# Single-chunk loads up to chunk 179 and for the last seven whole chunks of the weight stream

### What does this kernel compute?

```python
proj = x @ w_in                        # z, xbc, dt, q, k, v, ga, gb
xbc = silu(causal_depthwise_conv(xbc, conv_w, conv_b))
y = ssd_chunked(xs * ..., dt, a, bm, cm)          # Mamba-2 SSD branch
y_ssd = rms_norm(y * silu(z)) * ssd_norm_w
y_att = sliding_window_sink_attention(q, k, v, sinks)
merged = sigmoid(ga) * (y_ssd @ w_pa) + sigmoid(gb) * (y_att @ w_pb)
x = layer_norm(ALPHA * x + merged @ w_o)
gate, up = split(x @ w_gu)
x = layer_norm(ALPHA * x + (silu(gate) * up) @ w_down)
```

### What was edited?

The range in which each load holds one chunk ends at a fixed number, 180, in place of that of the last tall chunk (165). With that, pairs begin at chunk 180, which lies in slot 0 of the ring; chunk 165 lies in slot 5. At the end of the stream the last 10 chunks (seven whole ones and the three pieces) are loaded one by one, before the last 4. What is computed, and the order of the chunks, stay as they are; the layout of the weights in memory follows from the plan.

```diff
 LANDINGS = 12
 ALONE = 6
+LONE = 180
+LONE_END = 7
 TUPLES = 6
...
     total = len(cols)
-    mixer = max(c for kind, c, t, details in chunk_steps if kind == "tall")
-    lone = set(range(mixer)) | set(range(total - len(LAST_COLS) - 1, total))
+    lone = set(range(LONE)) | set(range(total - len(LAST_COLS) - LONE_END, total))
     loads, held, chunk, at, begin = [], [], 0, 0, 0
```

### What did one profiled run look like?

The page is one execution under the profiler, slowest core; times in us unless marked ns, Lnnn a source line. Parts: engine busy times, 40 slices in busy tenths (PEclk is TensorE's granted clock), DMA queues, the critical chain, the costliest instruction groups (busy, mean ns, idle before and its releaser), DMA issues.

```text
span 969.6 us, 10850 instructions; the slowest of 8 cores (6.7 to 969.6 us)
## 1 busy us (share of the span) xinstructions
PE 863.8 (89%) x4546; PEld 458.7 (47%) x4546; DVE 328.5 (34%) x525; ACT 239.4 (25%) x343; POOL 68.2 (7%) x138
## 2 busy tenths in 40 slices
PE   6899989999999999997999988889777877787776
PEld 4656656666666666655666633323222222332222
DVE  3667338367463573552755521010000000000001
ACT  4534225345253454341433210011000000000000
POOL 1000000100000000000000000000000000000000
PEclk9999999999999999999999999989999999999999
DMA  8989988888988899989688789999999999999995
GB/s 343 422 348 371 332 318 332 345 317 320 348 342 321 308 339 347 337 311 349 234 326 332 270 356 424 427 428 399 428 429 429 425 431 427 425 431 427 428 429 212
DMA packets 37439, 353.08 MB, mean 364 GB/s; under 512 B 4168, under 2 KB 4168, under 8 KB 5648
## 3 DMA queue, kind: packets, MB, share of 16 engines
q1 hardware_dynamic: 19728, 180.64, 46.1%
q0 software_dynamic: 17648, 171.71, 45.0%
q10 hardware_dynamic: 16, 0.05, 0.0%
HBM read 351.86 MB, written 0.52 MB: 363 GB/s over the span
## 4 chain that ended last, share of the span: by engine, by line
PE 59%; DMA 38%; DVE 1%; issue 1%; SPq 1%; ACT 1%; DVEq 0%; ACTq 0%
DMA ring_sb<-weights 38%; PE wide_ps L614 28%; PE tall_ps L654 16%; PE tall_ps L656 8%; PE tall_ps L674 2%; PE turn_ps L573 1%; PE turn_ps L727 1%; DVE w_lo_sb L1084 1%; ACT w_hi_sb L826 0%; PE y_ps L753 0%; PE turn_ps L805 0%; PE turn_ps L785 0%; PE turn_ps L734 0%; PE turn_ps L771 0%; PE tall_ps L699 0%
## 5 line engine op out<-in xcount | busy, mean ns | idle before, releaser
L654 PE MATMUL tall_ps<-x_hl_sb,w_hi_sb 128*128 128x512 f32 x640 | 235.1, 409 | 9.8 <-DVE w_lo_sb L1084 9.8
L614 PE MATMUL wide_ps<-ring_sb,x_t_sb 128*64 128x512 f32 (+1 forms) x768 | 161.6, 567 | 39.7 <-DMA ring_sb<-weights 38.3
L656 PE MATMUL tall_ps<-x_hl_sb,w_lo_sb 128*128 128x256 f32 x640 | 181.3, 283 | 0.0
L1084 DVE TENSOR_TENSOR w_lo_sb<-ring_sb,w_hi_sb 128x1024 fp32r<-128x1024 f32 (+1 forms) x98 | 116.5, 1213 | 139.1 <-ACT w_hi_sb L826 138.4
L654 PEld LDWEIGHTS tall_ps<-x_hl_sb,w_hi_sb 128*128 128x128 f32 x640 | 122.1, 191 | 70.2 <-issue 40.2
L614 PE MATMUL wide_ps<-ring_sb,x_own_sb 128*64 128x512 f32 x640 | 144.9, 598 | 0.0
L495 POOL DMA_DIRECT2D ring_sb<-weights x123 | 65.2, 530 | 871.2 <-PE wide_ps L614 610.5
L656 PEld LDWEIGHTS tall_ps<-x_hl_sb,w_lo_sb 128*128 128x128 f32 x640 | 122.9, 192 | 0.0
L614 PEld LDWEIGHTS wide_ps<-ring_sb,x_t_sb 128*64 128x64 f32 x768 | 54.4, 138 | 144.4 <-issue 95.7
L826 ACT ACTIVATE w_hi_sb<-ring_sb 128x1024 fp32r<-128x1024 f32 (+1 forms) x98 | 99.6, 1044 | 75.3 <-DMA ring_sb<-weights 43.4
L614 PE MATMUL wide_ps<-ring_sb,hidden_t_sb 128*64 128x512 f32 (+2 forms) x368 | 80.2, 579 | 22.9 <-DMA ring_sb<-weights 22.9
(11 more groups left out here) (169 smaller groups left out, 579.4 us busy)
## 6 DMA issues: line engine op xcount, KB each, us to landing
ring_sb<-weights SPq DMA_DIRECT2D x86, 1024.0 KB, 10.2
ring_sb<-weights POOLq DMA_DIRECT2D x42, 2048.0 KB, 20.5
ring_sb<-weights SPq DMA_DIRECT2D x41, 2048.0 KB, 20.6
ring_sb<-weights POOLq DMA_DIRECT2D x79, 1024.0 KB, 9.8
x_raw_sb<-x_win SPq DMA_DIRECT2D x4, 512.0 KB, 5.8
ring_sb<-weights SPq DMA_DIRECT2D x1, 576.0 KB, 5.8
x_own_sb<-x_own SPq DMA_DIRECT2D x1, 536.0 KB, 21.7
ring_sb<-weights POOLq DMA_DIRECT2D x1, 512.0 KB, 17.2
```

The costliest lines, as they stand in the source:

```text
L614: mm = pe.matmul(wide(w)[OWN * j:OWN * j + OWN, first:first + n], stationary(w, PER * k + i), weights[:, at:at + n], start=k == 0 and i == ...
L654: pe.matmul(bank, hi[:, cols], x.rearrange("p o t -> p (o t)"), start=m == 0 and k == 0, stop=False, skip_group_check=True)
L656: mm = pe.matmul(bank[:, 0:SEQ], lo[:, cols], x[:, 0, :], start=False, stop=m == 1 and k == KT // 2 - 1, skip_group_check=True)
L1084: V.tensor_tensor(lo_of(chunk_of[chunk])[:, cols], weights[:, cols], high(index, m)[:, 0:cols.stop - cols.start].bitcast(F32), ALU.subtrac ...
```

### What were the times without the change?

| | before |
|---|---|
| time, median of 3 runs | 969.39 us (967.55 to 973.7) |
| the profiled execution, span of its slowest core (core 2) | 969.6 us |
| spans of the cores 0, 4, 6 | 958.1, 956.0, 956.8 us |
| TensorE busy | 863.8 us (89%) |
| moved by DMA | 353.08 MB, mean 364 GB/s |
| shares of the chain that ended last | PE 59%, DMA 38% |

### Faster or slower?

Run time went down by 1.1%.

The changed kernel takes 956.97 us (median; 955.73 to 961.83), the kernel before took 968.47 us beside it (964.81 to 973.7): a ratio of 0.9885, 95% interval 0.9842 to 0.9929, so 11.5 us less, with 6.9 to 15.3 us in the interval. In the profiled execution the slowest core, core 0, spans 960.1 us; cores 2, 4 and 6 span 951.7, 947.5 and 956.0 us.

A forecast was written before the change was run, and what follows sets the result against it. TensorE was taken to set the pace until about 558 us, then the transfers at 428 GB/s. The terms gave 969.4 - 3.7 - 3.5 = 962.2 us; predicted was 962.5 us, 956.5 to 969 in 8 of 10 cases.

The forecast's parts named there:

- What bounds the kernel: Whole stretch around the change: TensorE sets the pace until about 558 us, then the transfers at a steady 428 GB/s.
- the loads fall behind by one to two chunks: Where pace passes to transfers: a pair's wait for two slots and an empty slot delay loads; removing this gains 3.7 us.
- The end of the stream: Last loads: transfers end near 956.5 us, TensorE works 7.13 us after the last landing; single chunks gain 3.5 us, at most 4.5.
- The strongest way to the other side: Single loads move slower: 23 chunks at 2.8 us instead of 2.45 cost 8 us, so the time ends near 970.
- the shift: Everything after the pace passes to the transfers comes about 3.7 us earlier; without it the slow-load case ends at 973 us.
- The sum: Whole kernel: 969.4 - 3.7 - 3.5 = 962.2 us, predicted as 962.5 us.
- the likeliest class: Whole kernel's time within 1% of before, chance 0.72; faster by over 1% had 0.22, slower by over 1% 0.06.

The follow-up runs named there:

- pairs from 165, slot 9 filled: Against the changed kernel, pairs begin at chunk 165, not 180, and chunk 169 is loaded alone; 407.48 us from last tall matmul to end.
- pairs from 166: Against the changed kernel, pairs begin at chunk 166, slot 6, not at 180; 405.64 us from the end of the last tall matmul to the end.

### Why was the prediction right in direction and in range, and short in size?

**The main cause of the gain** is that loads are no longer held back at the place where the pace passes from TensorE to the transfers. With the loads of chunks 165 to 179 single and the pairs begun at an even slot (the new front), and nothing else changed, the time from the last tall matmul to the end fell from 412.1 to 405.2 us; with the last chunks loaded singly and nothing else changed (the new end) it fell to 410.0 us; with both to 403.9 us.

**What bounds the kernel: right.** The forecast said that TensorE sets the pace up to about 558 us, then the transfers at 428 GB/s, so that bytes moved ahead of that point shift everything behind it. With the pairs begun at an odd slot again but twenty chunks later, inside the stretch that the transfers set, it cost nothing (404.0 against 403.9 us). From 500 to 560 us the DMA share on core 4 was 0.79 (300 GB/s) and is 0.91 now (347 GB/s). The Trainium skill's page "Perfetto Trace Analysis", section DMA Optimizations, says that where DMA engines are generally idle, splitting loads may finish the task sooner; the trace agrees for the idle slices of this stretch, in which the single loads filled the gaps.

**The step that failed: "the loads fall behind by one to two chunks", 3.7 us.** This part was mis-sized: it measured 6.8 us alone, 6.1 beside the new end. Counted were the slot left empty (a pair that does not fit in slot 9 alone begins again at slot 0) and the wait of a pair for its second slot. A third thing was missed: the pairs of the next lap around the ring lie in even slots, those of this lap in odd ones, so a new pair overlaps two old pairs and waits until the later of them is used up. This table comes from `load_plan` and says how many chunks must be used before a load may start:

```
chunk                           173  174  175  176  177
kernel before                   167  167  169  169  169
pairs from 165, slot 9 filled   164  167  167  169  169
pairs from 166                  164  166  166  168  168
changed kernel                  164  165  166  167  168
```

Before, chunks 173 and 175 come three chunks late, and 174 and 176 two; at 2.45 us a chunk the mean of 2.5 is 6.1 us, an estimate that agrees with the measured size. Three kernels that take these away one after another, all with the new end, measured 2.5 us for the empty slot, 1.8 us for the overlap and 1.75 us for the wait for a second slot, together the 6.1 us between the old and the new front.

The trace has the issues themselves. GpSimd's queue on core 4 in the kernel before (start us, us, ..., idle before), chunks 173/174 and 177/178:

```profile
546.75 0.53 POOL L495 DMA_DIRECT2D ring_sb<-weights  x1 [16.96 <-PE wide_ps L614]
550.18 0.53 POOL L495 DMA_DIRECT2D ring_sb<-weights  x1 [2.90 <-PE wide_ps L614]
```

and in the changed kernel, chunks 173, 175 and 177:

```profile
536.88 0.53 POOL L496 DMA_DIRECT2D ring_sb<-weights  x1 [7.41 <-PE wide_ps L615]
544.34 0.53 POOL L496 DMA_DIRECT2D ring_sb<-weights  x1 [6.93 <-PE tall_ps L657]
548.15 0.53 POOL L496 DMA_DIRECT2D ring_sb<-weights  x1 [3.29 <-PE wide_ps L615]
```

Chunk 173 starts at 536.88 us and not at 546.75, with the last tall matmul of this core at 544.04 and 544.36 us. Before the change GpSimd's queue stood still until the last tall chunk (some 5.8 us of TensorE's work, a wide chunk 1.8 us) and the one behind it were used up, and SyncE's next load, chunks 175/176, waited for two chunks more.

**The end of the stream: right in kind, too large.** Forecast were 3.5 us, measured 2.1 with the end alone changed and 1.3 added to the new front. The forecast took the transfers of core 2 to end near 956.5 us, from a mean of 158 GB/s over 20 us, as if they ran at full rate and then stopped. The DMA view of that core (kernel before, 940 to 970 us, slices of 0.75 us) shows them dying away from 955 to 958.7 us:

```profile
DMA  8998999998997999989976410000000000006920
GB/s 371 415 502 371 415 437 393 481 437 371 470 470 317 448 426 410 431 355 412 407 300 270 186 57 22 0 0 0 0 0 0 0 0 0 0 0 235 391 74 0
```

TensorE ended its matmuls at 962.3 us, 3.6 us behind and not 5.8, and not all of that can go: on core 4 with the end alone 2.4 us of matmuls still come after the last landing.

**The strongest way to the other side** was that single loads move slower, 2.8 us a chunk in place of 2.45. With a hundred more of them in the stretch that the transfers set the rate was 421 in place of 428 GB/s, 0.04 us a chunk: about a ninth of what was feared. So the 360 to 400 GB/s of 500 to 520 us are not the price of the size alone. (The change has 22 more such loads, not 23; and with the shift lost as well this way adds up to 974 us, not 973.)

**The sum.** 3.7 and 3.5 us were forecast; 6.1 and 2.1 came, 8.2 in all. That 7.2 lies close to 8.2 is partly luck, as the front was sized too small and the end too large. The slowest core's time fell by 11.5 us, from 968.47 to 956.97; for the 3.3 us that are left, no part of the change has been shown to be the cause. The range (956.5 to 969 us) held the time at its lower edge, and the likeliest class, within 1%, was not the one that came: the gain is 1.15%.

### What carries over to other kernels?

In a ring that one engine empties, look at the place where the pace passes from that engine to the transfers: every chunk by which the loads lag there comes back at about full price at the end, and the same lag later on costs nothing. When the size of the loads changes along the ring, work out for each load which earlier loads its place overlaps; an uneven begin can make each new load wait for two old ones. Large loads pay where the transfers set the pace (1.6% here), small ones, or pairs that lie evenly in the ring, just ahead of it, and small ones at the very end (0.6 to 2.1 us here).

### What did the runs show of the hardware?

In spells, a load of 1 MB can take 25 us and more to land, where others of its size take 5 to 10. The issues of the kernel before, 436 to 460 us (size, median us from issue to landing), on core 2:

```profile
ring_sb<-weights POOLq DMA_DIRECT2D x3, 1024.0 KB, 26.8
ring_sb<-weights SPq DMA_DIRECT2D x3, 1024.0 KB, 25.6
```

and on core 4:

```profile
ring_sb<-weights POOLq DMA_DIRECT2D x4, 1024.0 KB, 9.3
ring_sb<-weights SPq DMA_DIRECT2D x4, 1024.0 KB, 8.8
```

The chain of waits of core 2 leads from such a load to TensorE, which had stood still for 4.1 us:

```profile
429.98 27.48 DMA ring_sb<-weights
457.48 1.06 ACT w_hi_sb L826
458.57 1.24 DVE w_lo_sb L1084
```

Core 4 had such a spell too (medians of 21.0 and 23.5 us, 320 to 380 us), and its TensorE did not wait. On core 2 the granted clock was 0.50 (1.2 GHz) from 460 to 464 us, right behind that wait, and 1.00 again from 466 us. What the transfers still owed shows when the ring had no room for new loads; the DMA view of core 2, 455 to 475 us in slices of 0.5 us:

```profile
DMA  1909997997995310000000000000094779989999
GB/s 82 229 33 393 410 459 328 459 344 311 410 459 213 131 82 33 16 33 33 16 33 33 16 33 16 33 33 16 33 197 131 311 328 459 508 311 311 311 410 426
```

For some 7 us only 16 to 33 GB/s move, about a sixteenth of 428 (27), and the DMA share is 0.07 from 462 to 469 us. So one of the 16 engines seems to lag behind the rest by that much; the records don't name the engine, and this is argued from the rate. The Trainium skill's page "DMA: Bandwidth & Descriptors", section Why a DMA increments its semaphore by 16 and not by 1, says that a DMA runs on up to 16 engines that finish independently and only the full count means that all has landed; the long flights agree with that.

That core's TensorE waited 9.2 us in the stretch from 60 to 560 us, in the kernel before; core 0 of the changed kernel waited 8.3 us there (engine, line, what it waited for, us in total, times, longest):

```profile
PE tall_ps L655 <- DVE w_lo_sb L1085: 8.3, 3, 3.8
```

There too VectorE had waited for ScalarE, which splits a tall chunk together with it, and ScalarE for loads, 14.1 us in the spell from 100 to 125 us and 9.1 us from 400 to 425. Cores with no such wait in that stretch ended at 956 to 958 us before and 947 to 952 us after, those with one at 969.6 us before and 956 and 960 us after, and the slowest of four sets the metric. It is mostly the same core: on one chip core 2 was the slowest in 12 of 13 executions of the kernel before, and in all four executions of the changed kernel core 0 was. Why one engine lags, and why on that core, stays open.
